# Waiting on the last reader of a score bank, and reading one projected half a slot later

**Profile.** How to read it: one execution, slowest core, us unless ns; L and a number is a source line. 1 busy time by engine, 2 the same in 40 slices (tenths; PEclk the granted TensorE clock), 3 DMA queues, 4 the chain that set the end, 5 groups by cost and what they waited for, 6 DMA issues and landing times.

```text
span 2531.1 us, 32644 instructions
## 1 busy us (share of the span) xinstructions
PE 2317.1 (92%) x11898; PEld 1706.2 (67%) x11898; DVE 1767.3 (70%) x2820; ACT 1490.7 (59%) x2653; POOL 508.8 (20%) x198
## 2 busy tenths in 40 slices
PE   5899999999499999999979989899985999999994
PEld 2556666566378888888736666665664888888883
DVE  1437655475489999999825476537657999999995
ACT  0326433354288888988603354325425888888884
POOL 0000010000123344433300000100010333443333
PEclk8799999999699999999969999899997999999997
DMA  9503112210479999999990210303016999999995
GB/s 404 240 1 134 43 70 85 104 47 18 186 299 387 384 383 395 391 389 384 373 414 36 115 45 31 141 1 134 26 66 239 376 384 383 396 385 394 383 375 190
DMA packets 54286, 583.91 MB, mean 231 GB/s; under 512 B 6094, under 2 KB 6094, under 8 KB 22864
## 3 DMA queue, kind: packets, MB, share of 16 engines
q1 hardware_dynamic: 36288, 514.87, 49.7%
q0 software_dynamic: 14384, 54.36, 7.2%
q10 hardware_dynamic: 3456, 12.58, 1.4%
HBM read 544.04 MB, written 39.85 MB: 231 GB/s over the span
## 4 chain that ended last, share of the span: by engine, by line
PE 83%; DMA 7%; DVE 6%; issue 2%; ACT 1%; POOL 0%; ACTq 0%; SPq 0%; POOLq 0%; DVEq 0%
PE bank L1419 9%; PE bank L1418 9%; PE bank L1420 9%; PE bank L1201 8%; PE bank L1431 5%; PE bank L1433 5%; PE bank L1432 5%; DMA ring<-in_w_ada 4%; PE bank L1293 4%; PE bank L1276 3%; PE bank L1306 3%; PE bank L1337 3%; PE bank L1338 2%; PE bank L1339 2%; PE bank L1197 2%; PE bank L1198 2%
## 5 line engine op out<-in xcount | busy, mean ns | idle before, releaser
L1034 DVE TENSOR_TENSOR ring_r<-ring,w_hi 128x1024 fp32r<-128x1024 f32 x768 | 885.0, 1215 | 8.7 <-ACT w_hi L634 8.6
L634 ACT ACTIVATE w_hi<-ring 128x1024 fp32r<-128x1024 f32 x768 | 738.1, 1047 | 0.0
L1420 PE MATMUL bank<-w_hi,x_lo 128*128 128x512 f32 x1024 | 403.3, 394 | 0.0
L379 POOL TENSOR_TENSOR stat<-stat,neg_half 128x1 f32<-128x1 f32 (+2 forms) x88 | 73.0, 830 | 999.3 <-DVE stat L936 453.5
L574 ACT ACTIVATE pbuf<-pbuf,smin 128x256 f32<-128x256 f32 (+2 forms) x192 | 117.5, 612 | 251.7 <-DVE smin L856 251.4
L432 POOL DMA_INDIRECT residual<-nat,idx_t x16 | 156.3, 9771 | 400.8 <-DVE nat L1065 400.8
L1201 PE MATMUL bank<-ring,hT 128*128 128x512 f32 x512 | 226.5, 600 | 0.0
L1420 PEld LDWEIGHTS bank<-w_hi,x_lo 128*128 128x128 f32 x1024 | 193.0, 189 | 44.9
L1418 PE MATMUL bank<-w_hi,merged_hi 128*128 128x512 f32 x512 | 204.0, 398 | 12.4 <-DVE x_lo L1043 12.4
L1431 PE MATMUL bank<-w_hi,hid_hi 128*128 128x512 f32 x512 | 207.9, 406 | 0.0
L432 POOL DMA_INDIRECT residual<-xn,idx_t x16 | 139.2, 8701 | 330.2 <-DVE xn L1065 290.0
(11 more groups left out here) (204 smaller groups left out, 4022.1 us busy)
## 6 DMA issues: line engine op xcount, KB each, us to landing
ring<-in_w_gate SPq DMA_DIRECT2D x64, 2048.0 KB, 10.2
ring<-in_w_up SPq DMA_DIRECT2D x64, 2048.0 KB, 10.1
ring<-in_w_down SPq DMA_DIRECT2D x64, 2048.0 KB, 9.8
ring<-in_w_ada SPq DMA_DIRECT2D x24, 2048.0 KB, 23.8
ring<-in_w_in SPq DMA_DIRECT2D x16, 2048.0 KB, 24.5
ring<-in_w_out SPq DMA_DIRECT2D x8, 2048.0 KB, 10.0
residual<-X POOLq DMA_DIRECT2D x16, 512.0 KB, 3.0
normed<-xn POOLq DMA_DIRECT2D x16, 512.0 KB, 3.3
```

The source lines that it names most:

```text
L634: act.activation(w_hi[at % HI][:, :, :], ring[j][:, kk:kk + 2, :], ACT.Copy).then_inc(hi_ready, 1)
L1034: dve.tensor_tensor(ring_r[j][:, kk:kk + 2, :], ring[j][:, kk:kk + 2, :], full(w_hi[at % HI][:, :, :]), ALU.subtract).then_inc(lo_ready, 1)
L1420: ins = pe.matmul(out, lo, high, start=False, stop=(k == KT - 1))
```

**Timings so far.**

- time, median of 3 runs: 2531.16 us (2530.44 to 2535.91)
- profiled execution: its own time, its span: 2532.94 us, 2531.1 us
- TensorE matmul busy: 2317.1 us (92%)
- VectorE busy: 1767.3 us (70%)
- ScalarE busy: 1490.7 us (59%)
- chain that ended last: PE 83%, DMA 7%, DVE 6%, issue 2%, ACT 1%

**Computes.**

```python
hn = rmsnorm(x, g_mix) * (1 + sc1) + sh1
x = x + gt1 * token_mixers(hn, w_in, sink, q_gain, k_gain, rpb, g_grp, w_out)
hn = rmsnorm(x, g_ffn) * (1 + sc2) + sh2
x = x + gt2 * expert_choice_ffn(hn, w_router, w_gate, w_up, w_down)
...
# token_mixers: 16 heads in three groups, then one projection
oa = window_sink_attention(...)       # A, 8 heads: softmax(q k + mask, sink) v
ob = dense_block_attention(...)       # B, 4 heads: softmax(q k) v
oc = neighbourhood_attention(...)     # C, 4 heads: softmax(q k + bias) v
merged = jnp.concatenate([rmsnorm(oa, ...), rmsnorm(ob, ...), rmsnorm(oc, ...)], axis=-1)
return jnp.dot(merged, w_out)
```

**Change tried.** It has two parts. Before the scores of a pair of slots, TensorE waited once, for the exponential two slots back. Now it waits for each score by itself, for whoever reads the bank last: VectorE's sum for heads of A and C, ScalarE's exponential for B. And VectorE's read of the second projected half becomes an item of its own, `read_13`, one slot behind the matmuls that fill the bank; `turn_0`, `normed`, `turn_1`, `router_0` and `router_1` move one slot too, as do the first two items of `NEXT`. The other items of `AFTER` and `NEXT` stay where they were.

```diff
-AFTER += [(34, "norm"), (34, "turn_0"), (35, "normed"), (36, "turn_1"), (38, "router_0"), (39, "router_1")]
+AFTER += [(33, "read_13"), (34, "norm"), (35, "turn_0"), (36, "normed"), (37, "turn_1"), (39, "router_0"), (40, "router_1")]
...
-NEXT = [(67, "next_norm_0"), (68, "next_turn_0"), (70, "next_mod_0"), (74, "next_lo_0"), (75, "next_norm_1"), (77, "next_turn_1"),
+NEXT = [(68, "next_norm_0"), (69, "next_turn_0"), (70, "next_mod_0"), (74, "next_lo_0"), (75, "next_norm_1"), (77, "next_turn_1"),
         (81, "next_00"), (82, "next_01"), (83, "next_10"), (83, "next_mod_1"), (83, "next_hi_2"), (84, "next_hi_3"), (84, "next_lo_2"),
         (85, "next_11")]
...
-                    if kind in ("out_03", "out_13"):
-                        half = int(kind[4])
+                    if kind in ("out_03", "read_13"):
+                        half = int(kind[-2])
                         cols = slice(512 * half, 512 * half + 512)
-                        dve.wait_ge(side_full, len(SIDE) * it + SIDE[kind, i])
+                        dve.wait_ge(side_full, len(SIDE) * it + SIDE[f"out_{half}3", i])
...
                         dve.tensor_tensor(xn[:, cols], bank[7][:, :], gate[:, cols], ALU.mult).then_inc(side_free, 1)
-                        dve.wait_ge(side_free, len(SIDE) * it + SIDE[kind, i])
+                        dve.wait_ge(side_free, len(SIDE) * it + SIDE[f"out_{half}3", i])
...
                     if kind == "slot":
                         if k < UNITS and k % 2 == 0:
 
-                            if k >= 2:
-                                pe.wait_ge(probs_ready, UNITS * it + k - 1)
+                            for v in (k, k + 1):
+                                if v >= 3:
+                                    copied = unit(unit_at(v - 3))[0] != "B"
+                                    pe.wait_ge(biased if copied else probs_ready, UNITS * it + v - 2)
```

**Effect.** The edit cost 0.67% of the run time.

The changed kernel takes 2547.98 us (median of 6 runs, 2545.60 to 2549.18) against 2530.84 us in the runs beside it. The ratio is 1.0067, with a 95% interval of 1.0056 to 1.0077: slower by about 17 us. The profiled execution's span is 2546.9 us, 15.8 us more than before.

A forecast was written before the change was run, and what follows sets the result against it. The prediction took TensorE to set the end in the attention stages, with VectorE and ScalarE mattering only where TensorE waits for them. From 2531 us, minus 6 for score waits, 0 in mid-attention, plus 12 in tails: 2537 us, range 2524 to 2546.

The forecast's parts named there:

- In mid-attention the second part gains little; I count 0: Mid-attention: VectorE's wait for the projection and the V product's 1.02 us wait go, but VectorE's copy at 272.65 comes no sooner; 0.
- The tail between two sequences gets worse, 2 x 6 = 12 us: Tail, once per layer: second row transpose's copy falls behind the second weight split, router near 393.1, not 386.72; 12 us lost.
- some slack further on: Behind the tail's late router: slack may absorb a little of the 6.4 us delay; no size given.
- I count only 6 us saved: Score matmuls: 16.4 us idle for the exponential; scores start sooner, but V products still need VectorE's copy; 6 us saved.

**Why the prediction was wrong.**

The prediction was 2537 us, slower by 6, with a range of 2524 to 2546; the kernel takes 2547.98 us, slower by 17. The direction was right, the size not, and the direction owes something to luck. The sum had three terms: 6 us saved by the score waits, nothing from the moved items in mid-attention, 12 us lost in the two tails (the stretches between two sequences). In the traces, 15.8 us apart, the attention stages lose 6.0 us where the first two terms gave a gain of 6, the tails lose 6.3 and not 12, and 3.5 us lie outside both. With the tails at what they measured, the forecast's own sum would have come out at no change.

**The main cause of the measured outcome: the items behind the projection moved one slot.** The change has a part for the score waits and a part for VectorE's read and the moved items. The score waits alone take 2532.6 us (ratio 1.0003), the other part alone 2548.55 us (1.0066). With the read later but the items back at their old slots the kernel takes 2536.55 us (1.0019), so the moves cost 0.48%, about 12 us. Putting back only the second row transpose takes 2539.34 us (1.0033): 8.6 us from one item, and by the traces nearly all that it gives back inside stages and tails, 7.4 of 8.1 us, is in the tails.

**"In mid-attention the second part gains little; I count 0": the step that failed.** It was argued on VectorE alone, and there it held: VectorE's next copy came no sooner, at 271.83 against 272.65 in a trace that runs about 0.7 us ahead, and the V product's wait moved behind it. What was left out is what the moved items do on TensorE, and to VectorE's later waits. Of the 64 slots of a stage, slots 48 to 57, in which the moved items of the second tile run, take about 20.0 us in place of 18.04, in all four stages: 7.9 us, of which the stages give back 1.9 elsewhere. With the items at their old slots the stretch takes 18.07.

About half of it is TensorE's clock. Over 314 to 317 us the granted clock is 0.58, between the two levels of 2.4 and 1.2 GHz, and four transposes take 1.08 us in place of 0.60. When idle time ahead of it was filled with repeated transposes, the clock stayed at 1.00, and the stretch took 18.9 to 19.0 us. The second row transpose isn't what decides this: put back alone, it filled the same place on TensorE as before the change, and the clock fell in two of the four stages all the same. The other half lies, as far as the traces show, at the router: its second half now runs on TensorE behind a pair of score matmuls, and VectorE waits 1.07 us for it, where it waited for nothing, before it can go on to the next scores. No run moved the router alone.

**"The tail between two sequences gets worse, 2 x 6 = 12 us": right in its mechanism, half as large in the trace.** The second row transpose's copy on ScalarE fell behind another weight split. It was forecast to start at 392.5 and started at 392.30; the router was forecast at 393.1 and started at 392.98. That these times fit so well is in part luck: 1.45 us of the delay had been lost in the attention stage ahead, where the forecast saw no loss. Counted from the last exponential, the router starts 4.8 us later than before, and not all of that reached the end. In the kernel before, TensorE waited 5.1 us a little further on, for the low parts of the next weights; after, that wait is 0.6 us. From the last exponential of one sequence to the first of the next, the tails grew by 3.1 and 3.2 us, not by 6 each. The forecast's own words, some slack further on, named the place, but the slack was not sized. With the next sequence's items moved by one slot as well, the tails fell back to 148.73 and 149.35 us (after: 151.63 and 151.51, before: 148.49 and 148.33) and the kernel to 2544.21 us.

**"I count only 6 us saved" by the score waits: nothing was saved.** The scores waited 16.4 us in all before, and 7.3 us with the new waits alone. But the V products behind them then waited 23.0 us for VectorE's copies, not 17.4, and 4.1 us for ScalarE's, not at all before. What the scores gained, 9.1 us, the V products lost, 9.7 us. The forecast named VectorE's copy as its reason to count 6 us and not 16.4; these waits took back the rest too.

**What stays open.** Reading later with the items at their old slots still costs 0.19% (0.09 to 0.28%), nearly 5 us, though no stage shows a loss at the read. Which of the moved items other than the second row transpose cost the stages their time was not tested one by one, and what decides whether TensorE's clock falls in slots 48 to 57 is not shown. And of the 15.8 us between the two traces 3.5 us lie outside the stages and the tails, mostly in the stretches with the experts; with the score waits alone, in a kernel whose time didn't change, these were 2.4 us longer too, so it isn't shown that the change costs them.

**What to carry to other kernels.**

When items of a common schedule move by a slot, write out each engine's order around the move, and not only that of the engine the move was made for: here one copy slid behind a 3.9 us weight split on ScalarE, and half of the router behind a pair of score matmuls on TensorE, where VectorE waited 1.07 us for it. Where two waits stand in a row on the engine that sets the end, shortening the first pays only what the second leaves: look at what feeds the second before counting a gain. And before a delay is summed into the end, look for the next wait on the same engine: here one shrank from 5.1 us to 0.6, and about half of the router's delay reached the end.

**What the runs showed of the hardware.**

Two things were not expected. TensorE's granted clock fell inside a stretch that is dense with work: with 2.01 of 3 us busy it fell to a mean of 0.85, then 0.58, and the slots 48 to 57 took 0.9 to 1.2 us longer where that happened than where it didn't. Three kernels show it between stages or against each other. With the second row transpose put back alone, two stages kept the clock at 1.00 and took 19.02 us, and two fell to 0.72 and 0.75 and took 19.88 and 20.01 us, with the same TensorE instructions in the same order. With the later read and the moved items alone, three stages took 19.97 to 20.09 us with a clock of 0.69 in 5.5 us behind slot 52, while one stayed at 1.00 and took 18.89. And with the repeated transposes, all four stayed at 1.00. What decides it is not shown: with the items at their old slots TensorE had the same idle gap of 1.74 us, and the clock stayed at 1.00 in all four stages. The kernel before had such a fall too, elsewhere in its second stage (0.50 from 515.0 to 518.4 us).

In the tail, after TensorE had been busy for 0.02 of 5.00 us, the sixteen router matmuls ran at 0.50 and took 3.59 us in place of 1.85:

```profile
388.00:393.00 5.00, 0.02 (x1) 0.86 0.99 417
393.00:397.00 4.00, 4.00 (x18) 0.50 0.03 11
```

So a late release cost TensorE the wait itself and then up to half the speed of what followed. The second thing: more work was quicker. Eight extra transposes in each stage, put ahead of the idle time, shortened their stretch by 1.0 to 1.1 us.
